# Two projection units side by side while x arrives, and a fourth unit on unnormed x, at the start of a two-layer encoder

### Which function is being tuned?

```python
def hybrid_layer(x, cos, sin, norm_g, w_in, b_in, ...):      # x: (1, 512, 1024)
    h = rms_norm(x, norm_g)                                  # x * rsqrt(mean(x*x)) * g
    proj = jnp.einsum('bsd,de->bse', h, w_in) + b_in
    (a_q, a_k, a_v, i_q, i_k, i_w, a_z, b_q, ...) = jnp.split(proj, offsets, axis=-1)
    a_q = partial_rope(a_q, cos, sin)
    a_k = partial_rope(a_k, cos, sin)
    i_q = partial_rope(i_q, cos, sin)
    i_k = partial_rope(i_k, cos, sin)
    y_a = indexer_sparse_attention(a_q, a_k, a_v, i_q, i_k, i_w)   # index scores, top-k, attention
    ...
```

### Which lines change?

Units 0 and 1 are interleaved: half of unit 0's high-weight passes, half of unit 1's, then chunk by chunk in turn, then the low-weight passes. Unit 1's weights are loaded behind x's second piece, and unit 2's ahead of the third piece of x by tokens. Unit 3 in layer 0 uses unnormed x as well, so that its result is copied without bias and scaled on VectorE in a new step ahead of the ropes, and unit 4 is the first on h. The norm sum, the spread, the building of h and one weight split on GpSimd move accordingly.

```diff
@@
 XG_UNITS = 3
+RAW_X = (4, 3)
@@
-SPREAD = 16
+SPREAD = 10
@@ def schedule(l)
     if l == 0:
-        seq.extend((("passes", (0, 0, PASSES)), ("squares", 0), ("read", 0), ("norm_sum", 0), ("high", 2)))
-        seq.extend((("passes", (1, 0, SPREAD)), ("norm_spread", 0), ("passes", (1, SPREAD, PASSES)), ("h", 0), ("h", 1), ("unit", 1)))
-        seq.append(("passes", (2, 0, PASSES)))
-        seq.extend(("h", c) for c in range(2, DC))
+        seq.extend((("passes", (0, 0, DC)), ("passes", (1, 0, DC))))
+        for k in range(DC, 2 * DC, 2):
+            seq.extend((("passes", (0, k, k + 2)), ("passes", (1, k, k + 2))))
+        seq.extend((("passes", (0, 2 * DC, PASSES)), ("squares", 0), ("read", 0), ("high", 2)))
+        seq.extend((("passes", (1, 2 * DC, PASSES)), ("norm_sum", 0), ("unit", 1)))
+        seq.extend((("passes", (2, 0, SPREAD)), ("norm_spread", 0), ("passes", (2, SPREAD, PASSES))))
+        seq.extend(("h", c) for c in range(4))
         seq.append(("unit", 2))
+        seq.extend(("h", c) for c in range(4, DC))
@@
     seq.extend((("passes", (3, 0, PASSES)), ("unit", 3)))
+    if l == 0:
+        seq.append(("scale_ak", 0))
     seq.extend(("rope", u) for u in range(XG_UNITS))
@@ sync
                     load(l, 0, 0, full(0), DC)
-                    for c in range(2, DC, 2):
-                        load_x(c)
+                    load_x(2)
                     load(l, 1, 1, full(1), DC)
+                    load_x(4)
+                    load_x(6)
                     load_tokens(0)
                     load_tokens(1)
+                    load(l, 2, 2, full(2), DC)
                     load_tokens(2)
@@
-                    load(l, 2, 2, full(2), DC)
                     load(l, 3, 3, full(3), DC)
@@ gpsimd
-                for u in range(3):
+                done = 5 if l == 0 else 4
+                for u in range(done - 1):
                     split(l, u, u, DC)
                 for c in range(1, DC, 2):
-                    if c == (3 if l == 0 else 5):
-                        split(l, 3, 3, DC)
+                    if c == 5:
+                        split(l, done - 1, done - 1, DC)
@@ tensor
-                        product(l, n, n, 0, h_hi if n >= XG_UNITS else xg_hi, h_lo if n >= XG_UNITS else xg_lo, DC, first, to,
+                        product(l, n, n, 0, h_hi if n >= RAW_X[l] else xg_hi, h_lo if n >= RAW_X[l] else xg_lo, DC, first, to,
@@ scalar
-                if c == 1:
-                    high_part(0, 0, 0, 0)
-            high_part(0, 0, 0, 1)
+                if c % 2 and c < 4:
+                    high_part(0, 0, 0, c // 2)
@@
-                    if n < XG_UNITS:
-
-                        act.activation(iq[:, n, :] if n < U_IK else ik[:, :], src, ACT.Copy).then_inc(evac, 1)
+                    if n < RAW_X[l]:
+
+                        act.activation(iq[:, n, :] if n < U_IK else ik[:, :] if n == U_IK else ak[:, :], src, ACT.Copy).then_inc(evac, 1)
@@ vector
+                    elif kind == "scale_ak":
+                        dve.wait_ge(evac, evacs(l, U_AK))
+                        link(dve.tensor_tensor(ak[:, :], ak[:, :], spare[:, :], ALU.mult))
+                        link(dve.tensor_scalar(ak[:, :], ak[:, :], par[:, U_AK:U_AK + 1], None, ALU.add))
```

More of the change, by code:

```diff
@@ L604, in _ @@
             for l in range(DEPTH):
-                for u in range(3):
+                done = 5 if l == 0 else 4
+                for u in range(done - 1):
                     split(l, u, u, DC)
                 for c in range(1, DC, 2):
-                    if c == (3 if l == 0 else 5):
-                        split(l, 3, 3, DC)
+                    if c == 5:
+                        split(l, done - 1, done - 1, DC)
                     pool.wait_ge(h_hi_ready, l * DC + c + 1)
                     pool.tensor_tensor(h_lo[:, c, :], h_full[c % 4], h_hi[:, c, :].bitcast(F32), ALU.subtract).then_inc(h_odd, 1)
-                with pool.Fori(0, (PROJ - 4) // RAW) as i:
-                    for b in range(4, RAW + 4):
+                with pool.Fori(0, (PROJ - done) // RAW) as i:
+                    for b in range(done, RAW + done):
                         split(l, i * RAW + b, b, DC)
-                for u in range(4 + (PROJ - 4) // RAW * RAW, PROJ):
+                for u in range(done + (PROJ - done) // RAW * RAW, PROJ):
                     split(l, u, u, DC)
@@ L692, in _ @@
                         n, first, to = n
-                        product(l, n, n, 0, h_hi if n >= XG_UNITS else xg_hi, h_lo if n >= XG_UNITS else xg_lo, DC, first, to,
+                        product(l, n, n, 0, h_hi if n >= RAW_X[l] else xg_hi, h_lo if n >= RAW_X[l] else xg_lo, DC, first, to,
                                 (lambda k: pe.wait_ge(xg_ready, l * DC + k + 1)) if n == 0 else
-                                (lambda k: pe.wait_ge((h_even, h_odd)[k % 2], l * (DC // 2) + k // 2 + 1)) if n == XG_UNITS else None)
+                                (lambda k: pe.wait_ge((h_even, h_odd)[k % 2], l * (DC // 2) + k // 2 + 1)) if n == RAW_X[l] else None)
                     elif kind == "norm_sum":
@@ L1178, in _ @@
             for l in range(DEPTH):
-                base[0] = l * DVE_STEPS + PRE
+                base[0] = l * (DVE_STEPS + 2)
                 count[0] = 0
@@ L1430, in _ @@
                             last.then_inc(normed, 1)
-                assert count[0] == DVE_STEPS, count[0]
+                assert count[0] == DVE_STEPS + (2 if l == 0 else 0), count[0]
                 hold(dve, "dve")
```

### What did one profiled run look like?

The page is one execution under the profiler, slowest core; times in us unless marked ns, Lnnn a source line. Parts: engine busy times, 40 slices in busy tenths (PEclk is TensorE's granted clock), DMA queues, the critical chain, the costliest instruction groups (busy, mean ns, idle before and its releaser), DMA issues.

```text
span 1283.4 us, 19668 instructions
## 1 busy us (share of the span) xinstructions
PE 1264.1 (98%) x6438; PEld 1063.3 (83%) x6438; DVE 687.2 (54%) x1424; ACT 631.2 (49%) x1153; POOL 598.9 (47%) x759
## 2 busy tenths in 40 slices
PE   8999999999999999999999999999999999999997
PEld 6788888888988888888888888878888888888885
DVE  6799887755445221123687988785643621121143
ACT  6565676685534332323256466677754433233332
POOL 6654333423234555555675633433322455555462
PEclk9999999999999999999999999999999999999999
DMA  7223211221312323323242221122213223232321
GB/s 295 83 84 113 67 50 58 67 91 50 116 66 74 99 83 99 106 88 120 87 164 82 99 98 52 50 66 85 64 51 115 75 82 98 92 104 82 106 99 66
DMA packets 37047, 116.35 MB, mean 91 GB/s; under 512 B 4080, under 2 KB 4464, under 8 KB 36720
## 3 DMA queue, kind: packets, MB, share of 16 engines
q1 hardware_dynamic: 34672, 111.24, 26.0%
q10 hardware_dynamic: 2304, 4.20, 1.1%
HBM read 111.23 MB, written 4.19 MB: 90 GB/s over the span
## 4 chain that ended last, share of the span: by engine, by line
PE 92%; DVE 4%; ACT 2%; issue 1%; POOL 1%; DMA 0%; ACTq 0%; SPq 0%; DVEq 0%; POOLq 0%
PE acc L649 76%; PE ps_o L776 5%; PE ps_t L763 2%; PE ps_t L754 2%; PE ps_s L732 2%; PE ps_o L783 1%; PE ps_s L738 1%; DVE turn L1300 1%; DVE bk_lo_s L1280 1%; PE ps_s L721 1%; PE spare L714 1%; PE spare L795 1%; DVE prob L1321 0%; DMA xT<-x 0%; POOL h_lo L611 0%
## 5 line engine op out<-in xcount | busy, mean ns | idle before, releaser
L600 POOL TENSOR_TENSOR w_lo<-w_raw,w_hi 128x256 fp32r<-128x256 f32 x744 | 585.5, 816 | 664.2 <-ACT w_hi L843 664.0
L649 PE MATMUL acc<-h_hi,w_hi 128*128 128x512 f32 x1120 | 447.7, 400 | 0.7 <-POOL h_lo L611 0.7
L649 PE MATMUL acc<-h_lo,w_hi 128*128 128x512 f32 x1120 | 438.9, 392 | 0.0
L649 PE MATMUL acc<-h_hi,w_lo 128*128 128x512 f32 x1120 | 292.6, 395 | 0.0
L843 ACT ACTIVATE w_hi<-w_raw 128x1024 fp32r<-128x1024 f32 (+1 forms) x210 | 201.9, 961 | 119.2 <-PE acc L649 90.9
L649 PEld LDWEIGHTS acc<-h_hi,w_hi 128*128 128x128 f32 x1120 | 210.8, 188 | 41.6 <-POOL h_lo L611 1.8
L649 PEld LDWEIGHTS acc<-h_lo,w_hi 128*128 128x128 f32 x1120 | 210.8, 188 | 39.4
L649 PEld LDWEIGHTS acc<-h_hi,w_lo 128*128 128x128 f32 x1120 | 205.7, 188 | 40.3
L1442 DVE SCALAR_TENSOR_TENSOR gated<-prob,acc 128x512 f32<-128x512 f32 x16 | 11.0, 688 | 246.8 <-PE acc L649 246.8
L1085 ACT ACTIVATE prob<-acc,par_half 128x512 f32<-128x512 f32 x48 | 33.0, 688 | 147.2 <-PE acc L649 147.2
L1032 ACT ACTIVATE prob<-prob,neg_max 128x128 f32<-128x128 f32 (+3 forms) x128 | 70.6, 552 | 9.2 <-DVE neg_max L1321 8.9
(11 more groups left out here) (250 smaller groups left out, 1798.1 us busy)
## 6 DMA issues: line engine op xcount, KB each, us to landing
w_raw<-w_full SPq DMA_DIRECT2D x162, 512.0 KB, 3.4
w_raw<-w_mix SPq DMA_DIRECT2D x48, 256.0 KB, 2.6
rel<-rel ACTq DMA_DIRECT2D x16, 256.0 KB, 3.0
xT<-x SPq DMA_DIRECT2D x4, 512.0 KB, 6.0
stage<-x_tok SPq DMA_DIRECT2D x4, 512.0 KB, 9.8
xT<-x SPq DMA_DIRECT2D x1, 2048.0 KB, 9.3
x_kept<-xT SPq DMA_DIRECT2D x1, 2048.0 KB, 8.9
xT<-x_kept SPq DMA_DIRECT2D x1, 2048.0 KB, 8.1
```

The source lines that it names most:

```text
L600: last = pool.tensor_tensor(w_lo[:, slot, part, :], w_raw[:, raw, part, :], w_hi[:, slot, part, :].bitcast(F32), ALU.subtract)
L649: last = pe.matmul(acc[slot][:, :], w[:, slot, k, :], x[:, k, :], start=(place == 0), stop=(place == 3 * nk - 1))
```

### How fast was the old version?

| | before |
|---|---|
| median time | 1285.69 us |
| profiled execution: its own time, span of its profile | 1285.23 us, 1283.4 us |
| busy PE, DVE, ACT, POOL | 98%, 54%, 49%, 47% |
| PE share of the chain that ended last | 92% |
| mean granted TensorE clock | 0.998 |
| stretch 7.50 to 16.80 us: PE busy, DMA rate | 7.12 of 9.30 us, 402 GB/s |
| stretch 28.70 to 33.30 us: PE busy | 3.94 of 4.60 us |
| stretch 33.30 to 60.00 us: PE busy, DVE busy | 26.70 and 20.48 of 26.70 us |

### What was expected?

TensorE was taken as the busy engine, waiting for x; its 3.5 us gain would be taken back by VectorE's late ropes, net 0 to +0.9, likeliest +0.3 us. Forecast 1286.0 us, range 1283.2 to 1287.6.

### Faster or slower?

New time over old: 1.0023, so close to no change.

The changed kernel takes 1288.90 us (median) against 1285.66 us before, both in 14 executions each; the ratio is 1.0023 with a 95% interval of 1.0016 to 1.0030. It is slower, by 3.2 us. Two of its 14 executions were disturbed (1788.25 and 2541.88 us); the other twelve lie between 1287.94 and 1290.53 us, wider than those of before (1285.30 to 1286.82 us), and their median is 1288.55 us, 2.9 us above before. The profiled execution took 1290.43 us, with a span of 1288.6 us (before: 1285.23 and 1283.4 us), so it is one of the longer ones, above the median by 1.5 us.

A forecast was written before the change was run, and what follows sets the result against it.

The forecast's parts named there:

- no change: Whole kernel: time within 0.2% of before, likeliest net +0.3 us, chance 0.82.
- The mechanism that the prediction named: Layer 0's start: TensorE gains while x arrives, VectorE starts the ropes late, and TensorE waits at the first index scores.
- The lateness of the ropes: VectorE's rope chain, which began at 31.93 us, was to start some 2.4 us later, behind the scaling of ak.
- ak's arrival: The copy of ak, ended at 36.57 us before, was to come at about 33.1, its scaling ending at about 34.4.
- TensorE's lead: TensorE was to end unit 3 some 3.5 us earlier, at about 32.2 us.
- What VectorE carries to the first scores: With 1.48 us of slack ahead of iw, VectorE was to reach the stacks about 0.9 us late.
- the half microsecond that it expected back: Fewer splits on GpSimd beside the stack operations were to return perhaps half a microsecond.
- the 4 us of waits: TensorE's waits for x between 7.58 and 35.68 us: about 4 us beside at most 24.1 for 96 passes.
- From there both engines go on as before: Behind the first index scores TensorE and VectorE were to run unchanged: net 0 to +0.9 us, likeliest +0.3.
- The slow way that the prediction named: Late ropes collide with more GpSimd splits; VectorE hands 3 us to the top-k rounds: 1288.7 us; slower by over 0.2%: 0.05.

### Why was the prediction wrong?

The forecast was 1286.0 us within 1283.2 to 1287.6, "no change"; the kernel took 1288.9 us. The names used here: h is the normed x; ak is the result of unit 3, which the change makes VectorE scale; the ropes are VectorE's rotations of units 0 to 2; iw is a small row of unit 2 that TensorE transposes behind them; ik_s is the stacked result that the first index scores on TensorE need. The mechanism that the prediction named is the one that the runs show: TensorE gets ahead while x arrives, VectorE starts the ropes late, and TensorE waits for it at the index scores. Three of its sizes were off.

- **The lateness of the ropes: 2.4 us forecast, 4.2 us measured (36.16 against 31.93 us). This is the step that failed.** The sum took ak's arrival, at 33.1 us, as what the ropes wait for, and gave the building of h no term. Both limits came later. VectorE was busy with h until 34.84 us, 2.9 us later than before, when the ropes had also followed straight on h. And ak itself was there only at 34.82 us, 1.7 us later than forecast: 1.2 us because TensorE's lead was smaller, and 0.5 us because its copy stands behind h's last high parts on ScalarE. The scaling of ak then took 1.32 us, close to the 1.3 that the sum had for it. The first h was 3.29 us late (24.83 against 21.54): the last pieces of x by tokens now land behind unit 2's weights (the mean 1.27 us later), the square root waits on ScalarE behind unit 2's weight copy (another 0.93), and the spread of the norm stands behind ten passes of unit 2 (by then 3.29).

- **What VectorE carries to the first scores: 0.9 us forecast, or 0.4 with the half microsecond that it expected back; 3.5 us measured (58.44 against 54.93).** It adds up from the trace: +3.29 the first h, -0.38 building h, +1.32 scaling ak, +1.15 the ropes (17.63 us in place of 16.48), -1.45 the wait ahead of iw that was there before, -0.42 from iw to the scores. The returned half microsecond beside GpSimd was about right (-0.42), but the ropes, which the sum took as unchanged, paid more than that (+1.15).

- **TensorE's lead: 3.5 us forecast, 2.3 measured** (unit 4 at 33.41 against 35.68 us, forecast 32.2), and 1.4 us one unit on (39.73 against 41.12), since unit 4 now waits for h's last chunks. The estimate took nearly all of the 4 us of waits as saved; but the interleaved passes still waited for x. Thirty-two of them ran from 7.93 to 17.43 us, 9.5 us for 8.0 us of work at the rate that the sum used. That rate counts the tail of every eighth pass; by the 0.23 us from start to start, 32 passes need 7.4 us, and the 28.1 us of before hold nearly 6 us beside the 96 passes, in place of 4. The smaller lead cost no time, since TensorE waited for VectorE later anyway.

- **"From there both engines go on as before" did not hold in every execution.** In the profiled one TensorE's waits of 2.8 and 2.0 us were followed by a stretch at a granted clock of 0.54 (59.9 to 63.6 us), which cost 1.6 us. The Trainium skill, "TensorE: Matmul & The Clock Gate", section "What's actually happening", says that the throttled state is the default and activity releases it; the runs agree: with extra passes in the waits the clock stayed at 1.00 and the executions, which had spread from 1287.94 to 1290.53 us, lay between 1288.40 and 1288.94. But their median, 1288.65 us, is no lower than the 1288.55 us of the twelve executions without these passes, so the clock explains the longest executions and not the 3 us.

- **The slow way that the prediction named, 1288.7 us, met the time but not the road, which is luck.** It had the ropes colliding with GpSimd's splits and the delay handed to the top-k rounds. The ropes grew by 1.15 us, and their slower operations stand beside such splits in the trace; the larger part was late h and the scaling of ak, and the delay was paid at the first index scores.

The main cause, then: VectorE's chain from the norm over h, the scaling of ak and the ropes to ik_s starts late and grows, and the first index scores on TensorE wait for its end, 3.5 us later than before. With the ropes of two units cut to 32 columns, which shortens only that chain, the changed kernel took 1283.79 us, 2.0 us less than the kernel before, while the same cut left the kernel before at 1285.67 us against 1285.80. The change does gain on TensorE, if less than forecast; VectorE had 1.48 us to give and was asked for 5.38 (the end of the ropes, 53.79 against 48.41 us). How the 3.5 us divide among late h, ak and longer ropes is read from the trace and not shown by runs. Leaving out ak's scaling alone moved the scores by 1.9 us, but the time stayed at 1288.76 us. Making the norm early again brought the first h 3.6 us earlier and the scores only 1.2, at 1288.94 us, since ScalarE's order held h back by 1.90 us and ak came no sooner than 33.81 us. That the clock took back these partial gains is read from one execution of each.

### What carries over to other kernels?

When a change gives the busiest engine a lead, follow the engine that must meet it next, from its first step and not from the step that the diff adds: here the norm's steps, moved as a side matter, made the first h 3.29 us late, more than the added scaling (1.32 us). Look at every engine's order when such steps move: with the norm early again, ScalarE's changed order still held VectorE for 1.90 us. An engine whose wait is the only slack ahead of a meeting (1.48 us here) has no more than that to lend. A wait on TensorE can cost twice, once in time and once in the clock behind it, so a small relief that leaves one long wait right ahead of the work may show nothing in the time: the scores came 1.9 us earlier without ak's scaling, and the time stayed.

### What did the hardware show that was not expected?

- The clock after a wait falls at different places in nearly the same kernel. After the wait of 2.8 us at the transpose of iw it was 0.72 from 50.0 to 56.1 us in the kernel with the norm made early again, ahead of the first scores, and the steps behind them ran at the full clock (own time 1287.57 us). In the changed kernel it came behind them, with 0.54 from 59.9 to 63.6 us (1290.43 us). Between the first and the second index scores these two executions differ by 1.6 us (a shift against before that stays at 2.27 us in the one and grows from 3.51 to 5.09 in the other). In executions that spread like this a median can hide an edit that moves the scores by 1.9 us.

- VectorE's operations on two SBUF tiles take two durations. These rows of the changed kernel's timeline are the same multiply by cos, on iq while GpSimd splits weights and on ik between two splits:

```profile
37.23 3.91 POOL L608 TENSOR_TENSOR w_lo<-w_raw,w_hi 128x256 fp32r<-128x256 f32 x4
...
39.45 1.10 DVE L1238 TENSOR_TENSOR iq<-iq,consts 128x512 f32<-128x512 f32 x1
...
52.38 0.69 DVE L1238 TENSOR_TENSOR ik<-ik,consts 128x512 f32<-128x512 f32 x1
```

  It took 1.10 us beside the split and 0.69 us without. The Trainium skill, "SBUF — State Buffer", section "SBUF: two separate sides", says that VectorE and GpSimd contend for one shared pair of ports, which one holds for a whole instruction; the trace agrees in kind, with 0.41 us more.
